# Allocating a 64-byte mask behind all other SBUF buffers

**Trace summary.** One profiled execution on the slowest core, in us unless ns is written; L12 is line 12 of the kernel. 1 busy time (PEld: TensorE's weight loads), 2 busy tenths in 40 slices (PEclk: granted clock), 3 DMA queues, 4 the chain that ended last, 5 costly groups with the idle time before them and its releaser, 6 DMA issues.

```text
span 1032.4 us, 18144 instructions
## 1 busy us (share of the span) xinstructions
PE 996.0 (96%) x7023; PEld 896.4 (87%) x7023; DVE 771.0 (75%) x1450; ACT 611.3 (59%) x1145; POOL 163.1 (16%) x88
## 2 busy tenths in 40 slices
PE   8999999999999997899999999999999999999997
PEld 6979888888899886698878889998799999999876
DVE  4898779876867768876987576667556788867786
ACT  6635567574646867656647464566545566646465
POOL 3953102122100001000221220102000000201201
PEclk9999999999999998999999999999989999999998
DMA  9582155645544440034555555422404355554521
GB/s 370 186 243 83 51 194 170 225 178 191 184 180 180 170 164 1 1 129 170 192 197 183 192 186 181 169 91 79 163 1 155 132 203 171 198 197 161 178 77 41
DMA packets 25428, 160.50 MB, mean 155 GB/s; under 512 B 2944, under 2 KB 5248, under 8 KB 7296
## 3 DMA queue, kind: packets, MB, share of 16 engines
q1 hardware_dynamic: 24912, 158.28, 42.7%
q10 hardware_dynamic: 432, 1.07, 0.3%
HBM read 157.86 MB, written 1.49 MB: 154 GB/s over the span
## 4 chain that ended last, share of the span: by engine, by line
PE 84%; DVE 11%; issue 2%; ACT 2%; DMA 1%; POOLq 0%; DVEq 0%; ACTq 0%
PE bank L768 81%; PE obank L768 2%; DVE split_lo L630 2%; PE bank L931 1%; DVE tmp L2268 1%; DVE rowmax L2822 1%; DVE tmp L2260 1%; DMA x<-in_x 1%; DVE pt_lo L2260 1%; DVE hidden_parts L2260 1%; DVE probs L2264 1%; ACT probs L1591 0%; DVE x L2260 0%; ACT act_parts L1594 0%; DVE sq L2260 0%
## 5 line engine op out<-in xcount | busy, mean ns | idle before, releaser
L622 ACT ACTIVATE split_hi<-ring 128x1024 fp32r<-128x1024 f32 (+1 forms) x280 | 290.3, 1050 | 117.9 <-PE bank L768 117.7
L768 PE MATMUL bank<-act_parts,split_hi 128*128 128x256 f32 (+1 forms) x1696 | 316.9, 287 | 4.9 <-DVE act_parts L2260 2.3
L630 DVE TENSOR_TENSOR split_lo<-ring,split_hi 128x1024 fp32r<-128x1024 f32 (+1 forms) x221 | 269.8, 1230 | 30.0 <-ACT split_hi L622 29.3
L768 PEld LDWEIGHTS bank<-act_parts,split_hi 128*128 128x128 f32 x1696 | 263.2, 190 | 12.6 <-issue 5.6
L768 PE MATMUL bank<-hidden_parts,split_hi 128*128 128x512 f32 (+1 forms) x944 | 266.9, 349 | 2.8 <-DVE split_lo L630 2.5
L630 POOL TENSOR_TENSOR split_lo<-ring,split_hi 128x1024 fp32r<-128x1024 f32 (+1 forms) x59 | 143.2, 2439 | 675.0 <-ACT split_hi L622 672.6
L768 PE MATMUL bank<-act_parts,split_lo 128*128 128x256 f32 x880 | 247.2, 281 | 0.0
L768 PE MATMUL bank<-hidden_parts,split_lo 128*128 128x256 f32 x752 | 210.3, 280 | 0.0
L768 PEld LDWEIGHTS bank<-hidden_parts,split_hi 128*128 128x128 f32 x944 | 163.9, 188 | 28.9 <-DVE split_lo L630 3.1
L768 PE MATMUL bank<-mlp_parts,split_hi 128*128 128x512 f32 x512 | 178.7, 391 | 1.2 <-DVE mlp_parts L2268 1.2
L768 PEld LDWEIGHTS bank<-act_parts,split_lo 128*128 128x128 f32 x880 | 167.0, 190 | 0.0
(11 more groups left out here) (286 smaller groups left out, 1232.1 us busy)
## 6 DMA issues: line engine op xcount, KB each, us to landing
ring<-in_weights SPq DMA_DIRECT2D x140, 1024.0 KB, 4.8
ring<-in_weights SPq DMA_DIRECT2D x5, 768.0 KB, 4.2
ring<-in_weights SPq DMA_DIRECT2D x3, 512.0 KB, 4.8
shifted<-conv_rows SPq DMA_DIRECT2D x9, 142.0 KB, 5.4
x<-in_x ACTq DMA_DIRECT2D x2, 512.0 KB, 8.1
y<-in_mem SPq DMA_DIRECT2D x1, 1024.0 KB, 12.3
out<-x SPq DMA_DIRECT2D x4, 256.0 KB, 2.9
consts<-in_consts SPq DMA_DIRECT2D x1, 933.0 KB, 13.9
```

Source lines behind the costliest of these rows:

```text
L622: nc.scalar.activation(split_hi[:, w % SPLIT, 0:n], src, ACT.Copy).then_inc(sem("high_parts"), 1)
L630: (nc.vector if engine == "vector" else nc.gpsimd).tensor_tensor(split_lo[:, w % SPLIT, 0:n], src, split_hi[:, w % SPLIT, 0:n].bitcast(F32 ...
L768: return nc.tensor.matmul(dst, lhsT, rhs, start=start, stop=stop)
```

**Timings so far.**

| | before |
|---|---|
| time, median of 3 runs | 1033.55 us (1032.36 to 1033.67) |
| the profiled execution's own span | 1032.4 us |
| PE busy | 996.0 us, 96% |
| PE weight load busy | 896.4 us, 87% |
| VectorE busy | 771.0 us, 75% |
| ScalarE busy | 611.3 us, 59% |
| GpSimd busy | 163.1 us, 16% |
| DMA, mean | 155 GB/s |

**Computes.**

```python
def squared_relu_mlp(h, w_in, w_out):
    return jnp.square(jax.nn.relu(h @ w_in)) @ w_out          # 1024 -> 4096 -> 1024, two layers

# second block
u = causal_depthwise_conv(h @ w_up[i], conv_w[i], conv_b[i])  # 1024 -> 5632
gate, val = jnp.split(u, 2, axis=-1)
f = (jax.nn.gelu(gate, approximate=True) * val) @ w_down[i]   # 2816 -> 1024

# compressed attention: the mask of the change
s = jnp.einsum('bqghd,bngd->bqghn', qb, k_cmp) * scale
p_cmp = masked_softmax(s, (cmp_end[None, :] <= t[:, None])[None, :, None, None, :])
```

**Patch.** The mask `cmpbias_b` (32 bf16 elements, 64 bytes in each partition) is allocated behind `pos`, the last buffer, and no longer ahead of `gate_tok`. Everything that was allocated behind it begins 64 bytes lower: gate_tok, temps with all that lies over it (hidden_parts, pt_hi, pt_lo, vbd_lo, kd_lo, the gate weights), pT and pos. No instruction is added, removed or reordered.

```diff
@@ -510,7 +510,6 @@
         ident_b = sb("ident_b", [128, 128], BF16)
         cbias_b = sb("cbias_b", [128, 128], BF16)
         sbias_b = sb("sbias_b", [128, 384], BF16)
-        cmpbias_b = sb("cmpbias_b", [128, 32], BF16)
         gate_tok = sb("gate_tok", [128, TT, 36])
 
 
@@ -571,6 +570,7 @@
         slots2 = flatten(tmp2).rearrange("p (s t) -> p s t", s=4)
         pT = sb("pT", [128, 2, SEQ])
         pos = sb("pos", [128, SEQ], I32)
+        cmpbias_b = sb("cmpbias_b", [128, 32], BF16)
 
         banks = [ctx.enter_context(nc.psum_tensor(f"bank{n}", [128, 512], F32)) for n in range(NPS)]
```

**Effect.** New time over old: 0.9954, so close to no change.

The changed kernel takes 1029.34 us (median of 6 runs, 1028.16 to 1030.62) against 1033.42 us (median of 6, 1030.15 to 1033.93). The ratio is 0.9954, with a 95% interval of 0.9937 to 0.9971: 3.0 to 6.5 us less. The profiled execution's span is 1027.6 us, where it was 1032.4 us. All instructions and their order on each engine are the same.

What follows compares the result with a forecast made beforehand. TensorE was taken to set the end, with 84% of the chain of waits on PE. From 1033.5 us, 2.0 us for pairs and 0.2 us for groups were taken off, giving 1031.3 us, range 1030.0 to 1034.0 us.

Steps and rivals of the forecast that it cites:

- TensorE sets the end: Whole kernel: 84% of the chain of waits is PE, so a few nanoseconds per matmul reach the end directly.
- A pair from hidden_parts would come from 350.0 down to the 346.5 ns of mlp_parts: 512- and 256-wide matmuls from hidden_parts: 3.5 ns less a pair, 560 pairs all on the chain, 2.0 us in full.
- The groups of three: 384 matmuls of 256 columns, 192 groups: 0.7 us more if each gained as much as a pair, counted at a third.
- The cause might be nothing: Halves 16 KB apart in hidden_parts, 8 KB in mlp_parts, cause the difference; nothing moves, time stays 1033.5 us; 40%.
- the start is a multiple of 128 bytes: hidden_parts, begun 64 bytes past a multiple of 128, gets fast by beginning at one; likelier cause, about 60%.
- A loss at temps or pT: Matmul or VectorE pass on moved temps, attention operands or pT loses more than hidden_parts gains: near 1034.5 us; slower by over 0.2%: 0.06.

**Why the prediction was right in its direction and wrong in its size.**

The main cause: hidden_parts came to another distance from the weights' buffers, split_hi and split_lo, and TensorE works through the matmuls that read it faster: 3.6 us less in the traces, of the 4.1 us between the medians. A pair below is a matmul of 512 columns and one of 256 from the same weights' tile; a group of three is three matmuls of 256 columns; both are timed from start to start. Fillers of 32 or 64 bytes moved the buffers in eight further kernels. By the start of the activations less the start of the weights, modulo 128 bytes, these and the kernels before and after fall into three classes:

| distance mod 128 | kernels and buffers | a pair (512 and 256 wide), ns | a group of three, ns |
|---|---|---|---|
| 32 | hidden_parts after the change, moved down alone, moved 64 bytes up, and at its old place with the weights moved; mlp_parts and act_parts before, and moved together with the weights | 346.4 to 346.7 | 350.0 to 353.8 |
| 64 | hidden_parts 32 bytes past a multiple of 128 (one run) | 353.3 | 353.2 |
| 96 | hidden_parts before and moved back; mlp_parts and act_parts moved by 64 bytes; all three with only the weights moved | 350.0 | 360.0 |

At distance 32, groups are at 350.0 ns in some stretches and at 353 to 354 ns in others, also where their buffer was not moved (act_parts, 350.4 ns before and 353.8 ns in the kernel that moved hidden_parts alone by 32 bytes); a difference of 3 to 4 ns a group is thus not to be read as one of distance. Between 350 and 360 ns there is no such doubt.

The change took hidden_parts from distance 96 to 32. Moving it back took all of the gain away (ratio to the kernel before 1.0005), moving it alone gave all of it (0.9942), and leaving it at its old address while the weights moved with it gave it as well (0.996).

- *TensorE sets the end, so nanoseconds a matmul reach the time.* Right. The matmuls out of hidden_parts take 3.6 us less from start to start in the two traces, out of 4.1 us between the medians, whose interval is 3.0 to 6.5 us.
- *A pair from hidden_parts would come from 350.0 down to the 346.5 ns of mlp_parts, 2.0 us over 560 pairs.* Right: 346.7 ns, and 1.9 us summed over the trace.
- *The groups of three, 0.7 us at the most, counted at a third, 0.2 us.* This is the step that failed. It took over the gain of a pair, 3.5 ns. A group gained 10.0 ns, from 360.0 to 350.0, in the last feed-forward chunk, and 8.5 ns on average over all 192: 1.6 us instead of 0.2, and more than double even of the 0.7 at the most. The groups had their own comparison in the trace before: those from act_parts took 350.0 ns and those from hidden_parts 360.0 ns.
- *The cause might be nothing, at 40%, since the halves lie 16 KB apart.* It is not the halves: mlp_parts, with halves 8 KB apart, went from 346.5 to 350.0 ns when it was moved by 64 bytes. Discounting for it did not lower the central time, but the chances.
- *What makes it fast is that the start is a multiple of 128 bytes.* Right in its forecast, wrong as a reason, and so in part luck: the rule gave the right rate only because the change left the weights where they were. With all activations at multiples of 128 and only the weights moved, the kernel took 1039.96 us (ratio 1.0073 to the kernel before), and with hidden_parts 64 bytes past one and the weights moved too it took 1030.28 us. In the traces of before and after, the two readings can't be told apart, since the weights stood still.
- *A loss at temps or pT as the way to the other side.* Not seen: with those left at their old places and hidden_parts alone moved the kernel took 1028.23 us against 1029.34, ratios to before of 0.9942 (0.9924 to 0.9961) and 0.9954 (0.9937 to 0.9971), which overlap.

Together: 2.0 and 0.2 us were forecast, 1033.5 to 1031.3 us; 1.9 and 1.6 us are in the trace. The other 0.5 us between the medians lies within their scatter and is not assigned to anything. Runs of one kernel differ by more than that with the mean granted clock: the changed kernel took 1030.4 and 1030.6 us at 0.983, and 1028.2 to 1029.4 us at 0.987 and 0.988. Between the two profiled executions, a pause of TensorE near 73 us accounts for 1.3 us more (1.5 us before, 0.2 after); it was 1.4 us long in the kernel with hidden_parts alone moved, which was just as fast.

What stays open is the mechanism. The weights of a matmul are loaded while the one before it still runs, so that two streams are read from SBUF at once. In the trace of the kernel before, a matmul out of hidden_parts and the load for the next one start together:

```profile
190.15 0.39 PE L768 MATMUL bank<-hidden_parts,split_hi 128*128 128x512 f32 x1
190.15 0.19 PEld L768 LDWEIGHTS bank<-hidden_parts,split_lo 128*128 128x128 f32 x1
```

Another clash at the same addresses, between TensorE's reads and the writes by which the other engines fill split_hi and split_lo, is ruled out by the traces: leaving out pairs and groups of over 400 ns, in the kernel before the groups from hidden_parts take 359.9 ns with no such write during them (63 groups) and 359.8 ns with one (121), and the pairs 350.3 ns (30) and 350.4 ns (523). The Trainium skill, "TensorE: Matmul & The Clock Gate", "Step-by-step: what each phase is for", says that TensorE has two independent SBUF read ports, one for the streaming operand and one for the weights, and that "Loading the next tile's weights doesn't steal SBUF read bandwidth from the running matmul". If it is these two reads that meet, the traces do not quite agree with that sentence: the distance between the two operands changes the rate by 1% for a pair (346.7 against 350.0 ns) and 3% for a group of three (350.0 against 360.0 ns). That the clash is between the two reads was not measured by itself; only weights and activations were moved, never the weights' loads taken away. Distance 0, and distances that aren't multiples of 32, were not tried either; distance 64 was tried on hidden_parts alone.

**What to carry to other kernels.**

Where weights are loaded for every matmul, compare streams of the same shape from different buffers by their starts, form by form: a buffer whose stream is 1 to 3% slower than its sisters may simply lie badly against the weights, and here 64 bytes of filler or a small buffer allocated elsewhere repaired it. Keep the distance between the two operands, not the address of one: any small buffer put in between them can undo it, and here such moves changed the time by 4 us to the good and by 6 us to the bad. Price every form of instruction by its own two rows: the 3.5 ns of a pair, taken over for a group of three, were about a third of the 10.0 ns that a group gained.

**What the runs showed of the hardware.**

A difference of 64 bytes in where SBUF buffers lie is worth up to 1.1% of this kernel's time: from 1028.2 us with hidden_parts alone moved to 1040.0 us with only the weights moved, in medians. The effect isn't simply graded: with the activations starting 64 bytes past the weights modulo 128, in the one kernel that had this, the pairs are slowest (353.3 ns) and the groups of three near their fast rate (353.2 ns); at 96 the pairs lie between (350.0 ns) and the groups are slowest (360.0 ns). Two places of hidden_parts, 64 bytes below and 64 bytes above the old one, which are equal modulo 128 but not modulo 256, gave the same pairs (346.7 ns) and groups of 350.0 and 352.0 ns. The address of one operand alone did not decide: with hidden_parts at the very same place a pair took 350.0 ns, and 346.7 ns once the weights had moved by 64 bytes.
